# Second layer's attention: probabilities normalised before their transposition, value products with features on partitions, units from the longest to the shortest, gate tiles set between units

## The chip, the cores and the metric

The kernel runs on one core of one Trainium2 chip. The metric is the device time of one execution in microseconds (us). TensorE (PE) multiplies matrices, VectorE (DVE) and ScalarE (ACT) work on tiles, GpSimd (POOL) splits weights, and SyncE (SP) issues the weights' transfers. Each engine runs its own instructions in the order in which the program wrote them, and waits only on semaphores.

## The reference, cut to what matters

Six layers on a sequence of 512 tokens by 1024 features; the change touches the second one only, whose mixer is an attention with three groups of queries, keys and values (windows 128, 512 and 2048 with dilations 1, 4 and 16), 8 heads of 128 features, and one gate.

```python
def mixer_b(h, w_in, q_gain, k_gain, w_out):
    proj = h @ w_in
    n_qkv = 3 * N_B_GROUPS * B_WIDTH
    qkv = proj[..., :n_qkv].reshape(bsz, S, 3, N_B_GROUPS, B_HEADS, HEAD_DIM)
    z = proj[..., n_qkv:]
    for g, (window, dilation) in enumerate(B_PATTERNS):
        q = apply_partial_rotary(rms_norm(qkv[:, :, 0, g], q_gain[g]), cos, sin)
        k = apply_partial_rotary(rms_norm(qkv[:, :, 1, g], k_gain[g]), cos, sin)
        o, lse = dilated_window_attention(q, k, qkv[:, :, 2, g], window // dilation, dilation)
        ...
    wgt = jax.nn.softmax(jnp.stack(lses), axis=0)
    o = jnp.einsum('gbsh,gbshd->bshd', wgt, jnp.stack(outs))
    y = o.reshape(bsz, S, B_WIDTH).astype(h.dtype) * jax.nn.silu(z)
    return y @ w_out
```

The three groups' softmaxes, weighted by their own sums, are together one softmax over all the keys of the three groups, and that is how the kernel computes them: o = (sum of exp(s) v) / (sum of exp(s)). Then o is multiplied by silu(z) and projected.

## The kernel before

**The layer.** `mixer_b` exists once for each engine, written out in the engine's own order. It makes four passes (`i` = 0 to 3), each over two heads (`hh` = 0, 1). A pass first projects queries and keys (12 tiles of 128 features by 512 tokens, `tile_f`) and values (3 panels), from panels of weights that SP loads, ACT copies (`split`, L1178) and POOL subtracts (L319); each product is three matmuls (L504, L505, L506), which makes a tile of 24 matmuls. Then comes the part that the change touches; the next pass's projections follow directly behind it on PE.

**Units and groups.** A unit `u` is one head and one block `j` of 128 queries. It looks at `B_BLOCKS[j]` = 3, 6, 8, 10 blocks of 128 keys for j = 0, 1, 2, 3. `B_UNITS` lists the eight units of a pass, for each head j = 0, 1, 2, 3. `B_GROUPS` cuts each unit into groups of up to four key blocks: 3 | 4, 2 | 4, 4 | 4, 4, 2, so 16 groups `n` a pass.

**One unit, step by step.**

- PE `scores` (L712): queries by keys into three banks of PSUM, `psx` 4 to 6 in the program's numbers, of which there is one set. The next unit's scores wait until DVE has read them.
- DVE `scores` (L1941): adds the mask and takes the row maximum, PSUM to `PB` in SBUF, where units of even j lie at 0 and units of odd j at 1024; L1944 makes the negated maximum `nm`.
- ACT `exp` (L1359): exponential in place in `PB`, with the row sum in `stB`. DVE takes its reciprocal (L1946, `rcp`).
- PE `flip` (L725): transposes up to four blocks of a group into one bank; the banks follow `turn` = 7, 2, 3 by n modulo 3.
- The copy into `tmp` (`fe`): by DVE for even n (L1976), by ACT for odd n (L1406).
- PE `values` (L739): the products with `VB`, `tmp` being the stationary side, so that bank 0 gets queries on partitions and features in columns.
- DVE L1986 (`on`): multiplies the unit's 128x128 result by the reciprocal into `onB`. All units share bank 0, and the next unit's first `values` waits for it.
- PE `back` (L751): transposes `onB` into bank 1. When four units are there, DVE multiplies by the gate (L1951, `y`), ACT rounds (L1421) and DVE subtracts (L1790).

**The order.** PE's loop over n issues: the scores of unit u+1 where group n is the first of unit u; the flip of group n; the values of group n-2; `back` one step later. The scores of unit 0 and the two gate tiles (`z`, f = 0, 1, into banks 2 and 3) come ahead of the loop. DVE issues in the same loop: reduction, negation and reciprocal of unit u+1 (the last waits for ACT's exponential), the copy of group n, then `on`. ACT issues the exponential of unit u+1, then its copy. ACT has to load another table when it goes between Exp, Silu and Sqrt; Copy needs none. `ahead("B", "z", i)` on ACT splits a panel of the next pass, between the two Silu.

## Time and profile before

| what | value |
|---|---|
| median of 3 runs | 3388.53 us (3385.11 to 3389.82) |
| the profiled execution's own time | 3388.09 us |
| its span, first to last instruction | 3386.3 us |
| PE busy | 3201.2 us, 95% |
| DVE, ACT, POOL busy | 1671.2, 1081.4, 1564.2 us |
| the four stretches from the first scores to the next projection | 51.28, 52.93, 51.31, 52.92 us |

All durations below come from that one profiled execution. Its own time, 3388.09 us, is 1.8 us above its span and 0.44 us below the median of the runs. A row of the timeline gives start, length, engine, line, and in brackets how long the engine had been idle before it and what released it. A PE row's length holds the last matmul's way through the array, so the next instruction can start before it ends: the distance between two starts is what a step costs.

### The profile page before, as it was taken

What the parts mean: (1) busy time and instruction counts of PE and PEld (TensorE: products, weight loads), DVE (VectorE), ACT (ScalarE), POOL (GpSimd) and SP (SyncE); (2) the same over time, 40 slices, a digit from 0 to 9 for tenths busy, and PEclk for the clock granted to TensorE, in tenths of its full rate; (3) what the DMA queues carried; (4) which work ended last, traced back from release to release, by engine and by line L of the source; (5) the groups of instructions that cost most, each with busy time, mean ns of one, the idle gap of its engine ahead of it and who ended that gap; (6) DMA issues with size and microseconds to landing.
All of it is one profiled execution on the core that took longest, in us unless ns stands there. A gap on an engine that the chain in (4) does not pass through costs nothing.

```text
span 3386.3 us, 39299 instructions
## 1 busy us (share of the span) xinstructions
PE 3201.2 (95%) x16146; PEld 2636.2 (78%) x16146; DVE 1671.2 (49%) x2169; ACT 1081.4 (32%) x1423; POOL 1564.2 (46%) x1138
## 2 busy tenths in 40 slices
PE   6999999999999999999999799999999998889998
PEld 5988878787878788789887677766888676668886
DVE  5753474747373443535546466665222375741223
ACT  3221243333342332332212444444222332142221
POOL 3544475646473454444443411136554564445443
PEclk9999999999999999999999899999999999889998
DMA  4544421112121233345444111102233242023331
GB/s 143 172 162 139 146 98 64 63 63 66 60 75 51 87 100 89 98 135 177 149 150 134 59 42 38 50 30 95 90 98 100 75 160 89 14 69 93 100 100 62
DMA packets 278708, 320.03 MB, mean 95 GB/s; under 512 B 6771, under 2 KB 244994, under 8 KB 278339
## 3 DMA queue, kind: packets, MB, share of 16 engines
q1 hardware_dynamic: 239808, 245.38, 22.7%
q10 hardware_dynamic: 38722, 72.15, 6.3%
q8 instruction: 128, 2.10, 0.3%
q14 instruction: 50, 0.40, 0.0%
HBM read 311.22 MB, written 6.29 MB: 94 GB/s over the span
## 4 chain that ended last, share of the span: by engine, by line
PE 85%; DVE 8%; ACT 3%; issue 2%; POOL 1%; DMA 0%; ACTq 0%; SPq 0%; DVEq 0%; POOLq 0%
PE ps L504 24%; PE ps L505 24%; PE ps L506 24%; PE psx L935 2%; PE psx L712 1%; PE psx L695 1%; PE ps L739 1%; PE ps L967 1%; PE psx L504 1%; PE psx L505 1%; PE psx L506 1%; PE psx L673 1%; DVE PB L1941 1%; POOL Wl L319 1%; PE psx L640 1%
## 5 line engine op out<-in xcount | busy, mean ns | idle before, releaser
L319 POOL TENSOR_TENSOR Wl<-Wr,Wh 128x512 fp32r<-128x512 f32 x928 | 1276.3, 1406 | 1567.7 <-ACT Wh L1178 1567.7
L504 PE MATMUL ps<-Ah,Wh 128*128 128x512 f32 x2016 | 811.9, 403 | 31.8 <-DVE Al L1739 15.1
L506 PE MATMUL ps<-Ah,Wl 128*128 128x512 f32 x2016 | 789.2, 391 | 0.0
L505 PE MATMUL ps<-Al,Wh 128*128 128x512 f32 x2016 | 789.1, 391 | 0.0
L1178 ACT ACTIVATE Wh<-Wr 128x2048 fp32r<-128x2048 f32 x232 | 442.9, 1909 | 366.8 <-DMA Wr<-in_w_mlp_in_dram 110.2
L504 PEld LDWEIGHTS ps<-Ah,Wh 128*128 128x128 f32 x2016 | 381.1, 189 | 126.4 <-issue 39.2
L505 PEld LDWEIGHTS ps<-Al,Wh 128*128 128x128 f32 x2016 | 381.3, 189 | 86.2 <-issue 9.6
L506 PEld LDWEIGHTS ps<-Ah,Wl 128*128 128x128 f32 x2016 | 380.7, 189 | 80.8
L504 PE MATMUL ps<-Yh,Wh 128*128 128x512 f32 x1088 | 425.5, 391 | 1.7 <-DVE Yl L1790 1.7
L506 PE MATMUL ps<-Yh,Wl 128*128 128x512 f32 x1088 | 423.8, 389 | 0.0
L505 PE MATMUL ps<-Yl,Wh 128*128 128x512 f32 x1088 | 423.7, 389 | 0.0
L504 PE MATMUL ps<-Wh,Ah 128*128 128x256 f32 x960 | 278.3, 290 | 14.2 <-DVE Al L1739 11.8
L505 PE MATMUL ps<-Wl,Ah 128*128 128x256 f32 x960 | 273.8, 285 | 0.0
L506 PE MATMUL ps<-Wh,Al 128*128 128x256 f32 x960 | 273.7, 285 | 0.0
L504 PEld LDWEIGHTS ps<-Yh,Wh 128*128 128x128 f32 x1088 | 204.6, 188 | 44.5 <-DVE Yl L1790 2.2
L506 PEld LDWEIGHTS ps<-Yh,Wl 128*128 128x128 f32 x1088 | 204.4, 188 | 42.6
L505 PEld LDWEIGHTS ps<-Yl,Wh 128*128 128x128 f32 x1088 | 204.6, 188 | 42.0
L1834 DVE SCALAR_TENSOR_TENSOR macc<-modw,sc,macc 128x512 f32<-128x512 f32 x168 | 168.9, 1005 | 118.6 <-DMA modw<-in_w_mod_dram 112.1
L504 PEld LDWEIGHTS ps<-Wh,Ah 128*128 128x128 f32 x960 | 186.5, 194 | 16.9 <-issue 16.9
L505 PEld LDWEIGHTS ps<-Wl,Ah 128*128 128x128 f32 x960 | 186.6, 194 | 1.9 <-issue 1.9
L506 PEld LDWEIGHTS ps<-Wh,Al 128*128 128x128 f32 x960 | 186.4, 194 | 0.0
L1918 DVE RECIPROCAL rs<-rs 128x512 f32<-128x512 f32 x48 | 160.6, 3346 | 47.2 <-ACT rs L1353 47.1
(352 smaller groups left out, 3895.0 us busy)
## 6 DMA issues: line engine op xcount, KB each, us to landing
Wr<-in_a_w_in_dram SPq DMA_DIRECT2D x48, 1024.0 KB, 6.6
modw<-in_w_mod_dram ACTq DMA_DIRECT2D x96, 512.0 KB, 5.4
Wr<-in_b_w_in_dram SPq DMA_DIRECT2D x40, 1024.0 KB, 5.1
Wr<-in_w_mlp_in_dram SPq DMA_DIRECT2D x32, 1024.0 KB, 5.7
Wr<-in_w_mlp_out_dram SPq DMA_DIRECT2D x32, 1024.0 KB, 5.2
Wr<-in_a_w_out_dram SPq DMA_DIRECT2D x16, 1024.0 KB, 5.3
Wr<-in_c_w_in_dram SPq DMA_DIRECT2D x16, 1024.0 KB, 5.7
Wr<-in_attn_w_qkv_dram SPq DMA_DIRECT2D x12, 1024.0 KB, 5.1
```

The lines of the kernel that those rows point to most:

```text
L319: last = pool.tensor_tensor(E.Wl[:, s, part], E.Wr[:, s, part], E.Wh[:, s, part].bitcast(F32), ALU.subtract)
L504: pe.matmul(o, ah, bh, start=first, stop=False)
L505: pe.matmul(o, ah, bl, start=False, stop=False)
L506: return pe.matmul(o, al, bh, start=False, stop=last)
L640: m = pe.matmul(psx[:, 1, c:c + 1], t[:, r * P:(r + 1) * P], ones[:, 0:1], start=True, stop=True)
L673: m = pe.matmul(psx[:, 2 * f, t * P:(t + 1) * P], E.vst[:, f, t * P:(t + 1) * P], E.wsT[:, q, :], start=True, stop=True)
L695: pe.matmul(psx[:, 2 + r, :], ones[:], sq[:, r, :], start=True, stop=True).then_inc(*X.did("B", "ssq", i, t))
L712: m = pe.matmul(psf[:, pos * P:(pos + c) * P], QB[:, g, hh, j * P:(j + 1) * P], KB[:, g, hh, t * P:(t + c) * P], start=True, stop=True)
L935: m = pe.matmul(psf[:, c:c + k1 - k0], q[64 * r:64 * r + 64, h, j * P:(j + 1) * P], k[64 * r:64 * r + 64, h, k0:k1], start=True, stop=True)
L1178: act.activation(E.Wh[:, s, :], E.Wr[:, s, :], ACT.Copy).then_inc(*HI.did(p))
L1834: dve.scalar_tensor_tensor(t, w, E.sc2[:, k, who:who + 1], t, ALU.mult, ALU.add).then_inc(*V.did("mac", L, nb, who, k))
L1918: dve.reciprocal(rs[:, r, :], rs[:, r, :]).then_inc(*V.did())
```

## The change

- `B_UNITS` goes from j = 3 to j = 0 in each head: 10, 8, 6, 3 key blocks. The groups are now 4, 4, 2 | 4, 4 | 4, 2 | 3.
- A new function `weights` on DVE takes the reciprocal and multiplies the unit's part of `PB` (384 to 1280 columns) by it in place. `flip` waits for this instead of the exponential. It stands behind DVE's own copy in the loop.
- `values` exchanges its sides: `VB` is stationary, `tmp` moves, so the result has features on partitions and queries in columns, as `y` needs it. Each head has its own bank (`bank[hh]`), which `y` reads. `on`, `onB` and `back` are gone.
- The gate tile of the second head is computed behind the scores of unit 5 (where unit 4 begins) instead of ahead of the loop; its Silu stands there on ACT too. PE marks the gates' panel as used only then.

```diff
-B_UNITS = [(hh, j) for hh in range(2) for j in range(TT)]
+B_UNITS = [(hh, j) for hh in range(2) for j in reversed(range(TT))]
...
-            pe.wait_ge(*A.of("B", "exp", i, u))
+            pe.wait_ge(*V.of("B", "pn", i, u))
...
-            if q0 == 0:
-                into(0)
+            if q0 == 0 and u % TT == 0:
+                into(hh)
...
-                m = pe.matmul(bank[0][:, j * P:(j + 1) * P], tmp[:, n % 4, (pos % 4) * P:(pos % 4 + 1) * P],
-                              VB[:, g, t, hh * P:(hh + 1) * P], start=(pos == 0), stop=(pos == len(bl) - 1))
+                m = pe.matmul(bank[hh][:, j * P:(j + 1) * P], VB[:, g, t, hh * P:(hh + 1) * P],
+                              tmp[:, n % 4, (pos % 4) * P:(pos % 4 + 1) * P], start=(pos == 0), stop=(pos == len(bl) - 1))
...
-            for f in range(2):
-                tile_f(p, f, Ah, Al, (nb + f) % 4, ("B", "z", i, f), A.of("B", "z", i, f))
-            used(p)
-            whole = None
+            tile_f(p, 0, Ah, Al, nb % 4, ("B", "z", i, 0), A.of("B", "z", i, 0))
...
+                    if q0 == 0 and u == TT:
+                        tile_f(p, 1, Ah, Al, (nb + 1) % 4, ("B", "z", i, 1), A.of("B", "z", i, 1))
+                        used(p)
                     flip(i, n)
...
+    def gates(i, f):
+        act.wait_ge(*T.of("B", "z", i, f))
+        act.wait_ge(*X.of("B", "ssq", i, 10 + f))
+        act.activation(sq[:, f, :], ps[2 + f][:], ACT.Silu).then_inc(*A.did("B", "z", i, f))
...
-            for f in range(2):
-                act.wait_ge(*T.of("B", "z", i, f))
-                act.wait_ge(*X.of("B", "ssq", i, 10 + f))
-                act.activation(sq[:, f, :], ps[2 + f][:], ACT.Silu).then_inc(*A.did("B", "z", i, f))
-                if f == 0:
-                    ahead("B", "z", i)
+            gates(i, 0)
+            ahead("B", "z", i)
...
+                    if q0 == 0 and u == TT:
+                        gates(i, 1)
...
+
+        def weights(i, u):
+            j = B_UNITS[u][1]
+            w, po = B_BLOCKS[j] * P, 0 if j % 2 == 0 else 1024
             dve.wait_ge(*A.of("B", "exp", i, u))
             dve.reciprocal(stB[:, j, 3:4], stB[:, j, 2:3]).then_inc(*V.did("B", "rcp", i, u))
+            dve.wait_ge(*V.of("B", "rcp", i, u))
+            dve.tensor_scalar(PB[:, po:po + w], PB[:, po:po + w], stB[:, j, 3:4], None, ALU.mult).then_inc(*V.did("B", "pn", i, u))
...
-            dve.wait_ge(*X.of("B", "back", i, 4 * hh + 3))
             dve.wait_ge(*A.of("B", "z", i, hh))
-            dve.tensor_tensor(rs[:, hh, :], ps[1][:], sq[:, hh, :], ALU.mult).then_inc(*V.did("B", "yz", i, hh))
+            dve.tensor_tensor(rs[:, hh, :], ps[hh][:], sq[:, hh, :], ALU.mult).then_inc(*V.did("B", "yz", i, hh))
...
+                    if q0 == 0 and u + 1 < len(B_UNITS):
+                        weights(i, u + 1)
...
-                        dve.tensor_scalar(onB[:, u % 2, :], ps[0][:, j * P:(j + 1) * P], stB[:, j, 3:4], None,
-                                          ALU.mult).then_inc(*V.did("B", "on", i, u))
```

Where the second head begins. On PE before: L712 are scores, L725 flips, L739 values, L751 the transposition back. The scores here are those of the second head's units j = 1 and j = 2, the flip of three blocks is its unit j = 0.

```order
L739 MATMUL ps<-VB,tmp 128x128 x4
L751 MATMUL ps<-ident,onB 128x128
L712 MATMUL psx<-KB,QB 128x256 x3
L725 MATMUL ps<-ident,PB 128x128 x3
L739 MATMUL ps<-VB,tmp 128x128 x4
L712 MATMUL psx<-KB,QB 128x256 x2
L712 MATMUL psx<-KB,QB 128x128
L712 MATMUL psx<-KB,QB 128x384
L725 MATMUL psx<-ident,PB 128x128 x4
```

On PE in the changed kernel, where the second head begins: the scores are those of its unit j = 2, behind those of its unit j = 3. Then come the 24 matmuls of the gate tile, of which the first three are shown, and the first flip of unit j = 3 into the same bank, `ps3`.

```order
L739 MATMUL ps0<-tmp,VB 128x128 x4
L712 MATMUL psx<-KB,QB 128x256 x2
L712 MATMUL psx<-KB,QB 128x128
L712 MATMUL psx<-KB,QB 128x384
L504 MATMUL ps3<-Ah,Wh 128x512
L505 MATMUL ps3<-Al,Wh 128x512
L506 MATMUL ps3<-Ah,Wl 128x512
...
L725 MATMUL ps3<-ident,PB 128x128 x4
L739 MATMUL ps0<-tmp,VB 128x128 x2
L725 MATMUL psx<-ident,PB 128x128 x4
```

The transpositions back are gone. The two longest scores of the second head now follow each other with one flip of three blocks and one group of values between them, and the gate tile stands between the scores of j = 2 and the flips of j = 3.

DVE before, second head: its unit j = 1, its unit j = 2, and the two normalisations (L1986) that follow.

```order
L1941 ISA PB,stB<-psx,maskB 128x768
L1941 ISA stB 128x1
L1944 TENSOR_SCALAR stB<-stB 128x1
L1946 RECIPROCAL stB<-stB 128x1
L1976 COPY tmp<-ps 128x384
L1941 ISA PB,stB<-psx,maskB 128x1024
L1941 ISA stB 128x1
L1944 TENSOR_SCALAR stB<-stB 128x1
L1946 RECIPROCAL stB<-stB 128x1
L1986 TENSOR_SCALAR onB<-ps,stB 128x128
L1976 COPY tmp<-ps 128x256
L1986 TENSOR_SCALAR onB<-ps,stB 128x128
```

DVE in the changed kernel, from the start of a pass (L1930 is now the reduction, L1933 the negation, L1939 the reciprocal, L1971 the copy).

```order
L1930 ISA PB,stB<-psx,maskB 128x1280
L1930 ISA stB 128x1
L1933 TENSOR_SCALAR stB<-stB 128x1
L1939 RECIPROCAL stB<-stB 128x1
L1941 TENSOR_SCALAR PB<-PB,stB 128x1280
L1930 ISA PB,stB<-psx,maskB 128x1024
L1930 ISA stB 128x1
L1933 TENSOR_SCALAR stB<-stB 128x1
L1971 COPY tmp<-psx 128x512
L1939 RECIPROCAL stB<-stB 128x1
L1941 TENSOR_SCALAR PB<-PB,stB 128x1024
L1971 COPY tmp<-ps 128x256
```

The reciprocal, which waits for ACT, has moved behind the copy, and the new multiplication stands behind it; nothing on DVE reads a unit's result any more until `y`.

ACT in the changed kernel, where the second head begins (L1345 exponential, L1351 Silu, L1395 copy, L1410 the rounding in `y`).

```order
L1345 ACTIVATE PB,stB<-PB,stB 128x1280
L1395 ACTIVATE tmp<-ps 128x384
L1345 ACTIVATE PB,stB<-PB,stB 128x1024
L1351 ACT_TABLE_LOAD
L1351 ACTIVATE sq<-ps 128x512
L1395 ACTIVATE tmp<-psx 128x512
L1410 ACTIVATE Yh<-rs 128x512
L1345 ACT_TABLE_LOAD
L1345 ACTIVATE PB,stB<-PB,stB 128x768
```

Two table loads a pass are new here; before, all of a pass's Silu stood ahead of the loop.

## Rows read from the trace of the kernel before

**Rows 1.** The four stretches on PE: length, busy (instructions), granted clock, DMA share, GB/s.

```profile
553.81:605.09 51.28, 44.12 (x278) 1.00 0.13 42
716.85:769.78 52.93, 45.77 (x278) 0.97 0.13 41
881.52:932.83 51.31, 44.14 (x279) 1.00 0.13 42
1044.57:1097.49 52.92, 45.76 (x279) 0.97 0.12 41
```

**Rows 2.** One window of the second stretch, same columns.

```profile
754.00:759.00 5.00, 4.90 (x19) 0.66 0.00 0
```

**Rows 3.** Timeline of PE, first stretch: start, length, line, operation, [idle before].

```profile
565.45 1.46 PE L712 MATMUL psx<-KB,QB 128*128 128x256 f32 x6
...
574.45 1.06 PE L739 MATMUL ps<-VB,tmp 128*128 128x128 f32 x8
575.34 0.27 PE L751 MATMUL ps<-ident,onB 128*128 128x128 f32 x1
575.45 0.60 PE L725 MATMUL ps<-ident,PB 128*128 128x128 f32 x4
...
577.72 0.63 PE L725 MATMUL ps<-ident,PB 128*128 128x128 f32 x4 [0.55 <-ACT PB L1359]
...
585.63 1.97 PE L712 MATMUL psx<-KB,QB 128*128 128x256 f32 x8
587.44 0.60 PE L725 MATMUL psx<-ident,PB 128*128 128x128 f32 x4
...
591.07 0.94 PE L739 MATMUL ps<-VB,tmp 128*128 128x128 f32 x6 [2.36 <-DVE onB L1986]
...
597.81 0.63 PE L725 MATMUL ps<-ident,PB 128*128 128x128 f32 x4 [1.22 <-ACT PB L1359]
...
604.97 0.30 PE L751 MATMUL ps<-ident,onB 128*128 128x128 f32 x1 [0.53 <-DVE onB L1986]
```

**Rows 4.** Timeline of DVE, same stretch.

```profile
587.82 1.22 DVE L1941 CUSTOM_DVE_ANT_0 PB<-psx,maskB 128x1024 f32<-128x1024 f32 x1 [0.42 <-PE psx L712]
...
589.09 0.15 DVE L1944 TENSOR_SCALAR stB<-stB 128x1 f32<-128x1 f32 x1
590.55 0.16 DVE L1946 RECIPROCAL stB<-stB 128x1 f32<-128x1 f32 x1 [1.31 <-ACT PB L1359]
590.66 0.35 DVE L1986 TENSOR_SCALAR onB<-ps,stB 128x128 f32<-128x128 f32 x1
```

**Rows 5.** Timeline of ACT, same stretch.

```profile
589.27 1.15 ACT L1359 ACTIVATE PB<-PB,stB 128x1024 f32<-128x1024 f32 x1 [2.54 <-DVE stB L1944]
```

**Rows 6.** DVE by form: shapes, count | busy us, mean ns | idle.

```profile
L1941 DVE CUSTOM_DVE_ANT_0 PB<-psx,maskB 128x1280 f32<-128x1280 f32 x8 | 11.9, 1492 | 4.4 <-PE psx L712 4.2
...
L1941 DVE CUSTOM_DVE_ANT_0 PB<-psx,maskB 128x768 f32<-128x768 f32 x8 | 7.7, 958 | 53.3 <-PE psx L712 53.3
...
L1976 DVE COPY tmp<-ps 128x512 f32<-128x512 f32 x8 | 5.5, 691 | 7.2 <-PE ps L725 7.2
```

**Rows 7.** Groups of ACT by form, same columns.

```profile
L1359 ACT ACTIVATE PB<-PB,stB 128x768 f32<-128x768 f32 x8 | 7.5, 934 | 18.1 <-DVE stB L1944 18.1
...
L1392 ACT ACTIVATE sq<-ps 128x512 f32<-128x512 f32 x8 | 4.8, 598 | 22.2 <-PE ps L506 22.2
```

**Rows 8.** Line L2139, fifth layer: a multiplication in place, ns min/median/max.

```profile
L2139 DVE TENSOR_SCALAR rs<-rs,stD x32: 589/620/1587, 1950.1 to 2250.3; 128x768 f32<-128x768 f32 x32
```

**Rows 9.** Timeline of POOL, first stretch: the split of a panel.

```profile
562.69 4.99 POOL L319 TENSOR_TENSOR Wl<-Wr,Wh 128x512 fp32r<-128x512 f32 x4 [9.23 <-ACT Wh L1178]
```

**Rows 10.** Timeline of ACT, start of the second layer: a table load.

```profile
433.73 1.28 ACT L1195 ACT_TABLE_LOAD   x1 [0.44 <-PE psx L569]
435.03 0.26 ACT L1195 ACTIVATE rc<-psx,eps 128x4 f32<-128x4 f32 x1
```

More of the change, by code:

```diff
@@ L738, in values @@
                 g, t = bl[pos]
[L739 to L740 removed]
+                m = pe.matmul(bank[hh][:, j * P:(j + 1) * P], VB[:, g, t, hh * P:(hh + 1) * P],
+                              tmp[:, n % 4, (pos % 4) * P:(pos % 4 + 1) * P], start=(pos == 0), stop=(pos == len(bl) - 1))
             m.then_inc(*X.did("B", "pv", i, n))
[L742 to L753 removed]
+            if q0 + 4 >= len(bl) and u % TT == TT - 1:
+                emptied[hh] = V.of("B", "yz", i, hh)
         for i in range(4):
@@ L788, in mixer_b @@
                         scores(i, u + 1)
+                    if q0 == 0 and u == TT:
+                        tile_f(p, 1, Ah, Al, (nb + 1) % 4, ("B", "z", i, 1), A.of("B", "z", i, 1))
+                        used(p)
                     flip(i, n)
-                ready, whole = whole, None
                 if n >= 2:
-                    whole = values(i, n - 2)
-                if ready is not None:
-                    back(i, ready)
-            back(i, whole)
+                    values(i, n - 2)
             X.also("B", "end", i)
@@ L1406, in mixer_b @@
                         act.activation(tmp[:, n % 4, 0:w * P], tb[:, 0:w * P], ACT.Copy).then_inc(*A.did("B", "fe", i, n))
-                if whole is not None and B_UNITS[whole][1] == TT - 1:
+                if whole is not None and whole % TT == TT - 1:
                     y(i, B_UNITS[whole][0])
@@ L1976, in mixer_b @@
                         dve.tensor_copy(tmp[:, n % 4, 0:w * P], turn[n % 3][:, 0:w * P]).then_inc(*V.did("B", "fe", i, n))
-                ready, whole = whole, None
+                    if q0 == 0 and u + 1 < len(B_UNITS):
+                        weights(i, u + 1)
+                if whole is not None and whole % TT == TT - 1:
+                    y(i, B_UNITS[whole][0])
+                whole = None
                 if n >= 2:
                     u, q0 = B_GROUPS[n - 2]
-                    hh, j = B_UNITS[u]
-                    if q0 + 4 >= B_BLOCKS[j]:
+                    if q0 + 4 >= B_BLOCKS[B_UNITS[u][1]]:
                         dve.wait_ge(*X.of("B", "pv", i, n - 2))
-                        dve.wait_ge(*V.of("B", "rcp", i, u))
-                        if u >= 2:
-                            dve.wait_ge(*X.of("B", "back", i, u - 2))
-                        dve.tensor_scalar(onB[:, u % 2, :], ps[0][:, j * P:(j + 1) * P], stB[:, j, 3:4], None,
-                                          ALU.mult).then_inc(*V.did("B", "on", i, u))
                         whole = u
-                if ready is not None and B_UNITS[ready][1] == TT - 1:
-                    y(i, B_UNITS[ready][0])
             y(i, 1)
```

20 lines of the change are left out of this document (5 added, 15 removed).

## The prediction

> **What bounds the kernel now.** PE is busy 95% of the span, so I read first where it is not. The busy time by stretch shows the second layer's attention as four like stretches, one for each pass, from the first scores to the next projection: 208.44 us together, with PE busy 44.1 of 51.3 us in an undisturbed one [rows 1]. The projections between them are the same before and after, and PE hardly waits there, so what a stretch loses or gains reaches the end in full. Two of the four are 1.6 us longer than the others at a mean granted clock of 0.97 [rows 1]. In the second, the clock is 0.66 of full over the 5 us that follow a wait of 2.4 us, so for most of that window it was at 1.2 instead of 2.4 GHz [rows 2]. The same wait left the first and third stretch at full clock.
>
> Inside a stretch I take PE's timeline, for what a step costs (distance of starts) and for what ended each wait. Per 128x128 value product: four in 0.89 us, 0.222 each. A transposition costs 0.11, forth or back. Score products of 256 columns: 1.81 us for a unit of eight key blocks, so 0.45 each [rows 3]. A stretch then holds 54 value products (12.0), 54 flips (5.9), 8 transpositions back (0.9), two gate tiles (11.0: from 553.81 to 565.45, less 0.67 for the first unit's scores, three products of 0.222) [rows 1, 3] and scores of twice 0.67, 1.35, 1.81 and 2.25 (12.2): 42.0 us of work. The other 9.3 us are waits, together with what each wait costs beyond its gap, since a result leaves the array about 0.2 us after the next instruction could have started.
>
> The largest waits have three sources. First, the normalisation `on` stands on DVE behind the next unit's reduction and reciprocal: before the values at 591.07 PE waits 2.36 us, because L1986 starts only at 590.66, behind a reciprocal that waited 1.31 us for ACT [rows 3, 4]. Second, unit j = 3 comes last in each head, and its flips wait for its exponential (0.55 and 1.22) with little other work left [rows 3]. Third, the end: the last transposition back waits 0.53 for `on` [rows 3].
>
> **The change part by part, per stretch.**
>
> *Removed on PE:* eight transpositions back, 8 x 0.11 = 0.9 us. *Removed on DVE:* eight L1986 and the waits for them, the 2.36 and the 0.53 above among them. The value products with exchanged sides are again 128x128 by 128x128 with one weight load each: 0, as nothing in the rows tells the sides apart.
>
> *Added on DVE:* a multiplication in place of 384 to 1280 columns per unit, behind the reciprocal. The trace of before has none in this layer; the nearest is L2139, in place, f32, a scalar per partition, 768 columns: 0.59 at best, 0.62 in the middle, 1.59 at worst [rows 8]. I take 0.62, and by its slope against one of its fixed costs (about 0.2, like the tiny operations here, 0.15 to 0.16 [rows 4]) 0.40, 0.62, 0.76 and 0.90 us for 3, 6, 8 and 10 blocks. The bounds are half of this and 2.6 times it (1.59 for 0.62). One of the eight falls into the split on POOL, which starts about when ACT has done its part of it, 9 us into the stretch, and lasts 5 us [rows 9]; I give that one the difference of worst and middle, 1.0 us.
>
> *Moved:* I walked the new order through all three engines with these steps. Between engines I used what the timeline shows: scores to reduction 0.38 (587.44 to 587.82); 1.27 from reduction to negation at 1024 columns, 1.54 and 1.00 at 1280 and 768 by their means; negation to exponential 0.18; exponential to reciprocal 1.28 at 1024 columns (589.27 to 590.55), 1.06 at 768 [rows 3 to 7]. The same walk through the old order gives 50.8 us where the trace has 51.3, so it misses 0.5 us, which I add again below. In the new order these waits of PE are left:
>
> - Values of the first group, 1.40. DVE copies that group behind the reduction of unit 1: 0.38 + 1.27 + 0.12 for the negation + 0.73 for the copy and its handing over, less 1.10 for the ten flips beside it. PE waits 1.40 where it waited about as much (behind the reduction of j = 1) before.
> - First flip of each head's unit j = 1, 0.59, twice. Scores to reduction 0.38, reduction 1.00, to the exponential 0.18, exponential 1.06, reciprocal 0.17, multiplication 0.62 and 0.08 to PE: 3.49, less 2.90 of flips, values and the scores of j = 0 beside it.
> - Scores of unit 5, 0.80. There is one set of score banks: 0.38 + 1.54 + 0.11 for the reduction of the 1280 columns of unit 4, less 0.33 (three flips) and 0.90 (values) between the two scores.
> - First flip of the second head, 0.82. It goes into bank 3, where the gate tile was just made, so it waits for the tile's way out (0.20) and the Silu (0.60 and its handing over, 0.62) [rows 7].
> - The last flip, 0.19, for the multiplication of unit 7.
>
> Together 4.4 us. The gate tile in the middle (5.5 us) covers the whole chain reduction, exponential, reciprocal and multiplication of units 4 and 5, which are the two longest. The longest unit of the first head is covered by the first gate tile. The last unit has only three blocks, and behind the last values PE goes straight into the next pass; bank 0 was read long before, and bank 1 is wanted only one tile (5.5 us) later.
>
> *Added on ACT:* two table loads a stretch, 1.28 each. The one before the second Silu starts behind the exponential of unit 5 and lies beside the gate tile. The one before the exponential of unit 6 ends 0.6 us before its input. Without that cover each would cost up to 1.3. What is queued behind the middle Silu on ACT is the odd copies; the first of them is wanted 1.5 us after it. The panel of the gates is marked as used some 20 us later, and SP waits for that to load the third panel of the next pass; it is split only after the first tile of that pass, some 20 us after the mark. So nothing there.
>
> What a table load costs beside its row is where the Trainium skill speaks against the change. The row: load at 433.73, 1.28 long, and the next ACTIVATE starts at 435.03, 0.02 behind it [rows 10]. The Trainium skill (ScalarE: Activation LUTs, What ACT_TABLE_LOAD costs) gives 1283 ns and a drain of 1380 ns on top, 2.66 us in all. By the row a stretch is 46.4 us; by the page it would be some 2.8 us more, as ACT would then reach the exponentials of units 1 and 6 and the middle Silu too late. The trace disagrees with that drain, so the sum goes by the row.
>
> **The sum.** Work 42.0 - 0.9 = 41.1; waits 4.4; the 0.5 that the walk misses; and 0.5 for the one multiplication beside POOL (of its 1.0 us the walk shows 0.5 reaching the flip): 46.4 us (46.5 before rounding the steps, 46.4 by the walk). Four stretches are 185.6 against 208.4: 22.8 us less. Of that 3.6 is transpositions, 16 waits, and 3.2 the clock, as the longest wait is now 1.4 us and I expect no stretch at 1.2 GHz. The profiled execution took 3388.1 us, so 3365.3; it lies 0.4 below the median of the runs, hence **3365.5 us** or a little more.
>
> **The rivals.**
>
> *The multiplication is slower (0.12).* DVE multiplies at twice the assumed length throughout, through the contention that L2139's worst row shows or because it runs slower on this tile. For: 1.59 exists [rows 8]. Against: POOL works only 5 us of the stretch [rows 9]. The walk gives 1.9 to 2.4 us more a stretch: 3373 to 3375; at 2.5 times it is 3381.
>
> *A table load holds ACT for twice its row (0.05).* Then ACT is late at three places as above, some 2.6 us a stretch: 3376.
>
> *The clock still falls (0.08).* It fell after waits of 2.4 us in two of four stretches [rows 1, 2]. The new waits are shorter, but the 0.80 and the 0.82 stand within one gate tile of each other. At 1.6 us a stretch: 3369 in two, 3372 in all four.
>
> *More is gained (0.06).* The missed 0.5 us belongs to `on` and goes with it, and the multiplication does not meet POOL: 45.5 a stretch, 3361.5; with a multiplication at half length 44.7, so 3358.5.
>
> *The waits only move (0.04).* PE's waits stay 9 us a stretch, now for the multiplication and the Silu, and only the transpositions go: 3384.5.
>
> *Slower (0.03).* The multiplication lies in series: nothing covers it, since scores run one unit ahead only and DVE holds it behind a reduction. Reciprocal and multiplication are then 8 x 0.84 = 6.7 us a stretch, with 0.8 for the Silu, against 0.9 for the transpositions and 0.5 at the end: 6.1 x 4 = 24 us, 3412. It decides from the point at which more than a fifth of the 6.7 us is uncovered and the new order saves nothing else. For: flips wait for exponentials even now. Against: half of the multiplications have a gate tile or a long unit's values beside them.
>
> **How the numbers follow.** The forecast's own case (0.62) reaches from 3361 to 3369. A measurement of this kernel tells about 0.2% (6.8 us) from no change. Range 3359 to 3374: it takes in the forecast, the clock, the larger gain but for its end, and half of the slower multiplication; left out are the rest of that, the table load, the moved waits and the slower case, some 0.2. Faster by over 0.2%: 0.93, all cases but the last two. Within: 0.04. Slower: 0.03.
>
> **What the new profile would show.** The four stretches, again from first scores to the next projection, at 46 to 47 us each and clock 1.00; no wait of PE over 1.5 us; the multiplication of 768 columns at 0.6 and of 1280 at 0.9; the first flip behind the middle gate tile waiting for ACT's Silu, about 0.6 by the gap; the two new table loads followed at once by work or by a wait for another engine. I am wrong if value products cost more than 0.222, if the multiplications take over 1.5 times the assumed, or if the flips of the long units wait for them.

## The result, and the profile after

| what | before | changed kernel |
|---|---|---|
| median of the runs | 3389.18 us (3385.11 to 3392.52, 4 runs) | 3360.39 us (3359.89 to 3361.26, 4 runs) |
| the profiled execution's own time | 3388.09 us | 3360.60 us |
| its span | 3386.27 us | 3358.84 us |
| the four stretches together | 208.44 us | 183.87 us |
| the rest of the span | 3177.84 us | 3174.97 us |

The ratio is 0.9915, with a 95% interval from 0.9904 to 0.9927: 0.85% faster, 28.8 us. Timed twice more against the kernel before, the changed kernel gave 0.9923 and 0.9913 (below). Of the 27.4 us by which the two spans differ, 24.6 lie in the four stretches where 22.8 were forecast, and 2.9 lie outside them, in code that did not change.

The four stretches of the changed kernel on PE: start and end, length, busy time (instructions), granted clock, DMA share, GB/s. They answer to [rows 1].

```profile
553.49:599.46 45.97, 42.08 (x270) 1.00 0.15 47
711.20:757.19 45.99, 42.10 (x271) 1.00 0.14 47
868.93:914.89 45.96, 42.07 (x271) 1.00 0.14 47
1026.63:1072.59 45.96, 42.06 (x271) 1.00 0.15 47
```

All four are now alike and at full clock. An undisturbed stretch loses 5.3 us (51.28 to 45.97), and the second and fourth lose 1.65 us more each, which was the clock. PE's busy time falls by 2.0 us a stretch and its idle time by 3.3 (from 7.2 to 3.9). There is one profile of the kernel before, so how often its stretches fall to the lower clock is known from that execution alone.

PE's timeline in the first stretch of the changed kernel (start, length, line, operation, [idle before <- what ended it]). Each wait inside the stretch is here, to be held against [rows 3].

```profile
563.36 0.82 PE L725 MATMUL ps<-ident,PB 128*128 128x128 f32 x6
565.44 1.13 PE L739 MATMUL ps<-tmp,VB 128*128 128x128 f32 x8 [1.26 <-DVE tmp L1971]
566.40 1.46 PE L712 MATMUL psx<-KB,QB 128*128 128x256 f32 x6
568.28 0.63 PE L725 MATMUL psx<-ident,PB 128*128 128x128 f32 x4 [0.41 <-DVE PB L1941]
568.75 1.06 PE L739 MATMUL ps<-tmp,VB 128*128 128x128 f32 x8
569.64 0.60 PE L725 MATMUL ps<-ident,PB 128*128 128x128 f32 x4
...
571.59 0.63 PE L725 MATMUL ps<-ident,PB 128*128 128x128 f32 x4 [0.23 <-DVE PB L1941]
...
578.21 1.97 PE L712 MATMUL psx<-KB,QB 128*128 128x256 f32 x8 [0.60 <-DVE stB L1930]
...
586.35 0.65 PE L725 MATMUL ps<-ident,PB 128*128 128x128 f32 x4 [0.69 <-ACT sq L1351]
...
594.52 0.63 PE L725 MATMUL ps<-ident,PB 128*128 128x128 f32 x4 [0.67 <-DVE PB L1941]
...
597.53 2.17 PE L739 MATMUL ps<-tmp,VB 128*128 128x128 f32 x18
```

Six waits are left, 3.87 us, the longest 1.26; before there were ten, 7.05 us, the longest 2.36. The last 18 records (nine value products) run without a wait into the next projection, which starts at 599.46. A value product costs what it cost: 568.75 to 569.64 is 0.89 for four, as in [rows 3].

DVE's multiplications, by form of tile (shapes, count | busy us, mean ns | idle before):

```profile
L1941 DVE TENSOR_SCALAR PB<-PB,stB 128x1024 f32<-128x1024 f32 x8 | 9.3, 1159 | 0.3
...
L1941 DVE TENSOR_SCALAR PB<-PB,stB 128x1280 f32<-128x1280 f32 x8 | 7.1, 887 | 0.3
...
L1941 DVE TENSOR_SCALAR PB<-PB,stB 128x768 f32<-128x768 f32 x8 | 5.0, 620 | 0.3
...
L1941 DVE TENSOR_SCALAR PB<-PB,stB 128x384 f32<-128x384 f32 x8 | 3.4, 420 | 0.3
```

[rows 8] had a time for 768 columns only, 0.62 us, and it is met. The mean of 1024 columns is longer than that of 1280: it mixes two lengths, 0.75 and 1.56. The timelines show why. DVE, the first head's unit j = 2 and then the second head's:

```profile
566.38 0.16 DVE L1939 RECIPROCAL stB<-stB 128x1 f32<-128x1 f32 x1 [1.08 <-ACT PB L1345]
566.57 1.56 DVE L1941 TENSOR_SCALAR PB<-PB,stB 128x1024 f32<-128x1024 f32 x1
...
587.84 0.75 DVE L1941 TENSOR_SCALAR PB<-PB,stB 128x1024 f32<-128x1024 f32 x1
```

POOL, at the time of the first of them: the whole split, then its third and its fourth instruction alone.

```profile
563.87 5.40 POOL L319 TENSOR_TENSOR Wl<-Wr,Wh 128x512 fp32r<-128x512 f32 x4 [10.68 <-ACT Wh L1164]
...
566.32 1.26 POOL L319 TENSOR_TENSOR Wl<-Wr,Wh 128x512 fp32r<-128x512 f32 x1
...
567.55 1.72 POOL L319 TENSOR_TENSOR Wl<-Wr,Wh 128x512 fp32r<-128x512 f32 x1
```

The split of a weight panel runs from 563.87 to 569.27. The multiplication inside it takes 0.81 us longer, and the split takes 5.40 us, where it took 4.99 before [rows 9]. The multiplication starts during the split's third instruction and ends at 568.13, 0.55 us behind that instruction's end (567.58). The fourth instruction, which starts before the multiplication ends, takes 1.72 us instead of 1.26.

ACT in the same stretch, with three of its four table loads. Those at 583.48 and 590.69 are new; the fourth, at 559.28, stands ahead of the first Silu, as before.

```profile
563.81 1.28 ACT L1345 ACT_TABLE_LOAD   x1
565.10 1.15 ACT L1345 ACTIVATE PB<-PB,stB 128x1024 f32<-128x1024 f32 x1
...
583.48 1.28 ACT L1351 ACT_TABLE_LOAD   x1
585.70 0.60 ACT L1351 ACTIVATE sq<-ps 128x512 f32<-128x512 f32 x1 [0.94 <-PE ps L506]
...
590.69 1.28 ACT L1345 ACT_TABLE_LOAD   x1
592.50 0.94 ACT L1345 ACTIVATE PB<-PB,stB 128x768 f32<-128x768 f32 x1 [0.52 <-DVE stB L1933]
```

Behind both new loads ACT waits for another engine (PE's gate tile, DVE's negation), so they cost nothing. Behind the one at 563.81 the exponential follows 0.01 us after the load's end.

### The profile page after: what moved, and what is told of

Its sections match the earlier page's. It is cut to its first block, busy times and chain, and to the rows that moved or that the text cites. A ratio compares the mean times of both kernels' runs of the same rounds, so it can differ in the third digit from the quotient of the medians.

```text
span 3358.8 us, 39171 instructions
## 1 busy us (share of the span) xinstructions
PE 3187.1 (95%) x16114; PEld 2626.7 (78%) x16114; DVE 1681.8 (50%) x2169; ACT 1092.1 (33%) x1431; POOL 1564.4 (47%) x1138
## 3 DMA queue, kind: packets, MB, share of 16 engines
q1 hardware_dynamic: 239808, 245.38, 22.8%
## 4 chain that ended last, share of the span: by engine, by line
PE 85%; DVE 8%; ACT 3%; issue 1%; POOL 1%; DMA 1%; ACTq 0%; SPq 0%; POOLq 0%; DVEq 0%
PE ps L504 24%; PE ps L505 24%; PE ps L506 24%; PE psx L921 2%; PE psx L695 1%; PE ps L953 1%; PE psx L504 1%; PE psx L505 1%; PE psx L506 1%; PE ps L739 1%; PE psx L673 1%; PE psx L712 1%; POOL Wl L319 1%; ACT Wh L1164 1%; PE psx L640 1%
```

## The experiments

Two questions were open: which part of the change brings the gain, and which of the waits that are left is worth what. For each variant the expectation gives a length of the stretch, from the prediction's way of adding steps and waits, and the trace gives the measured one. "Stretch" below is the first of the four, unless another is named.

### The parts alone

**norm_order** keeps all of the change but the place of the second gate tile, which goes back ahead of the loop with its Silu:

```diff
-            tile_f(p, 0, Ah, Al, nb % 4, ("B", "z", i, 0), A.of("B", "z", i, 0))
+            for f in range(2):
+                tile_f(p, f, Ah, Al, (nb + f) % 4, ("B", "z", i, f), A.of("B", "z", i, f))
+            used(p)
...
-                    if q0 == 0 and u == TT:
-                        tile_f(p, 1, Ah, Al, (nb + 1) % 4, ("B", "z", i, 1), A.of("B", "z", i, 1))
-                        used(p)
...
             ahead("B", "z", i)
+            gates(i, 1)
...
-                    if q0 == 0 and u == TT:
-                        gates(i, 1)
```

> The changed kernel with both gate tiles ahead of the loop again (normalisation and order changed, gates as before). Chain theory: stretches 47.0 us, at full clock, 3367 to 3369 us, so the gates' place is worth 1.0 to 1.1 us a stretch, with PE waiting about 0.9 (first flip of the second head) and 1.3 (flip of its j = 1) in place of 0.8 for the Silu and 0.6. Queue theory: the same as norm_only. Order theory: the same as order_only less 3.6 us.

**norm_only** is norm_order with the old order of the units, so the multiplication and the exchanged value products alone:

```diff
-B_UNITS = [(hh, j) for hh in range(2) for j in reversed(range(TT))]
+B_UNITS = [(hh, j) for hh in range(2) for j in range(TT)]
```

> The changed kernel with the units in the old order (j = 0 to 3) and both gate tiles ahead of the loop: probabilities normalised before the flip, sides of the value products exchanged, no transposition back. Chain theory (the three parts help each other; each step waits by its own chain): the multiplication now lies between the exponential and the flips of the longest unit, which comes last in each head, so PE waits 1.7 and 4.3 us there; a stretch is 49.7 us against 51.3, so 6 us less in all and 3379 to 3388 us, depending on the clock after the 4.3 us wait. Queue theory (the time went with L1986 and the shared bank, the order is a detail): stretches near 47, 3365 to 3370. Order theory (longest first brings the gain): 3385, only the 3.6 us of transpositions.

**order_only** is the kernel before with the longest units first, and the normalisation `on` where it was:

```diff
-B_UNITS = [(hh, j) for hh in range(2) for j in range(TT)]
+B_UNITS = [(hh, j) for hh in range(2) for j in reversed(range(TT))]
...
-            if j == TT - 1:
+            if u % TT == TT - 1:
...
```

> The kernel before with its units from j = 3 to j = 0 in each head, nothing else. Chain theory: no gain, stretches 51.9 us (0.6 longer than before), since L1986 of the long unit stands behind two reductions and the first copy behind the reduction of 1024 columns: waits of 2.8 us ahead of the first values and again ahead of the second head's; 3388 to 3395 us. Queue theory: as before, 3388. Order theory: 3370, most of the gain.

| kernel | ratio to before (95%) | four stretches | their mean clock | sum |
|---|---|---|---|---|
| norm_only | 0.9988 (0.9979 to 0.9997) | 51.95, 52.21, 51.96, 52.04 | 0.93 in each | 208.2 |
| order_only | 1.0018 (1.0008 to 1.0028) | 54.52, 53.16, 54.51, 53.00 | 0.94, 0.97, 0.94, 0.97 | 215.2 |
| norm_order | 0.9925 (0.9911 to 0.9940) | 46.48, 46.47, 46.47, 46.47 | 1.00 in each | 185.9 |
| the whole change (after_again) | 0.9923 (0.9908 to 0.9938) | 45.94, 45.96, 45.95, 45.96 | 1.00 in each | 183.8 |

The medians are 3388.06 us for norm_only, 3396.54 for order_only and 3363.50 for norm_order. So neither half is worth anything alone: norm_only stays within 0.2% of before, order_only is about 0.2% slower, and both together save 22.6 us in the stretches. The queue theory (norm_only near 47 us) and the order theory (most of the gain in order_only) both failed. The gate tile in the middle is worth 2.1 us more in the stretches, too little for the medians of the runs to show (3363.50 for norm_order, 3363.85 with it).

A good part of this is the clock, by an estimate from the stretches' mean clock. All of order_only's loss is: its stretches fell once or twice each, where the kernel before fell in two of four, and at 1.65 us a fall [rows 1] they would be 51.2 to 51.5 us at full clock, as an undisturbed stretch of before. norm_only would be about 49.0 (worked out below), so 2.3 us a stretch shorter than before. By these estimates the order alone brings nothing, the multiplication and the exchanged sides alone 9 us in the four stretches, and both together 19 us, with another 3.3 us of clock. The halves help each other, and each alone also leaves waits behind which the clock fell. The traces show which waits.

norm_only, PE and then DVE, at the last unit of the second head (j = 3, ten blocks):

```profile
597.23 1.08 PE L725 MATMUL ps<-ident,PB 128*128 128x128 f32 x4 [4.10 <-DVE PB L1939]
```

```profile
592.79 1.48 DVE L1928 CUSTOM_DVE_ANT_0 PB<-psx,maskB 128x1280 f32<-128x1280 f32 x1
...
594.32 0.15 DVE L1931 TENSOR_SCALAR stB<-stB 128x1 f32<-128x1 f32 x1
595.99 0.16 DVE L1937 RECIPROCAL stB<-stB 128x1 f32<-128x1 f32 x1 [1.52 <-ACT PB L1344]
596.19 0.89 DVE L1939 TENSOR_SCALAR PB<-PB,stB 128x1280 f32<-128x1280 f32 x1
```

The longest unit comes last: its reduction, exponential, reciprocal and multiplication lie in series from 592.79 to 597.08, and PE has nothing left to do beside them. It waits 4.10 us (4.3 expected). Around the end of that wait the clock falls, in all four stretches of this profile; PE in three windows (length, busy, granted clock):

```profile
595.00:600.00 5.00, 2.77 (x13) 0.62 0.00 0
...
597.00:602.00 5.00, 4.77 (x23) 0.50 0.01 3
...
600.00:605.00 5.00, 5.00 (x34) 0.69 0.01 3
```

PE worked the 2.77 us up to 600.00 at half clock, and about 3.1 of the five behind (a mean of 0.69), and so lost about 2.9 us, by this estimate. Without that the stretch would be 49.0 us. The expectation of 49.7 knew no clock; it held the 0.5 us of the prediction's sum, of which more below. The profile is of the longer kind of run: of the ten, six took 3388.0 to 3389.3 us at a mean clock of 0.972 or 0.973 and four 3381.3 to 3382.8 us at 0.975, so in those the clock need not have fallen in all four.

order_only, PE at its two longest waits:

```profile
571.62 1.63 PE L739 MATMUL ps<-VB,tmp 128*128 128x128 f32 x8 [2.73 <-DVE tmp L1976]
...
591.68 0.94 PE L739 MATMUL ps<-VB,tmp 128*128 128x128 f32 x6 [2.71 <-DVE onB L1986]
```

and DVE ahead of the first of them:

```profile
569.25 0.15 DVE L1944 TENSOR_SCALAR stB<-stB 128x1 f32<-128x1 f32 x1
570.72 0.16 DVE L1946 RECIPROCAL stB<-stB 128x1 f32<-128x1 f32 x1 [1.31 <-ACT PB L1359]
570.80 0.67 DVE L1976 COPY tmp<-psx 128x512 f32<-128x512 f32 x1
```

The copy that PE waits for stands behind a reciprocal that waits 1.31 us for ACT, although it needs nothing of it. With `on` in its place behind the reduction of the next unit, the wait of 2.36 us of [rows 3] stays too, now as 2.71. The two waits were expected (2.8 us each, a stretch of 51.9). The clock behind them was not, and with it the median of 3396.54 us lies above the expected 3388 to 3395.

One thing these runs leave open: the first of these waits would also go if only the reciprocal were put behind the copy, where the change has it, with `on` kept. No run has that with the new order, so what the early normalisation gives beyond this better place of the reciprocal is not separated.

### What is left in the stretch

**bank1** puts the middle gate tile into bank 1, which is free there until the second head's first values. The first flip behind it then does not wait for the Silu:

```diff
-                        tile_f(p, 1, Ah, Al, (nb + 1) % 4, ("B", "z", i, 1), A.of("B", "z", i, 1))
+                        tile_f(p, 1, Ah, Al, 1, ("B", "z", i, 1), A.of("B", "z", i, 1))
...
-            act.activation(sq[:, f, :], ps[2 + f][:], ACT.Silu).then_inc(*A.did("B", "z", i, f))
+            act.activation(sq[:, f, :], ps[2 - f][:], ACT.Silu).then_inc(*A.did("B", "z", i, f))
```

> The changed kernel with its middle gate tile in bank 1, which is the second head's own result bank and empty until that head's first values, instead of bank 3, into which the next flip goes; the Silu reads it there. Chain theory: PE's 0.69 us gap ahead of the first flip of the second head goes and nothing takes its place, since the first values of that head come 2.2 us later and the Silu is out after 0.8: stretches 45.1 to 45.2 us instead of 46.0, some 3.3 us less in all (3357 to 3360 us). Rival (the Silu is late for something else as well): the wait moves to the first values or to the odd copy on ACT, stretches stay 46.0.

Measured: stretches of 45.07, 45.06, 45.06 and 45.04 us. The wait of 0.69 is gone and the stretch is 0.91 shorter, so this wait cost about 0.2 more than its gap. The median is 3358.03 us, the ratio to before 0.9906 (0.9891 to 0.9921).

**split_moved** has ACT copy the next pass's panel later, ahead of the exponential of the first unit of the second head, so that POOL's split leaves the multiplication of the first head's j = 2 alone:

```diff
             gates(i, 0)
-            ahead("B", "z", i)
...
+                    if q0 == 0 and u == TT - 1:
+                        ahead("B", "z", i)
...
```

> The changed kernel with ACT's split of a weight panel (1.9 us, which starts POOL's 5 us) taken from behind the first Silu and put ahead of the exponential of unit 4, where ACT is idle for 4.3 us; no work changed. In the changed kernel the multiplication of unit 1 (1024 columns) took 1.56 us beside POOL's split and the same one of unit 5, without POOL, 0.75. Contention theory: unit 1 falls to 0.75 and the multiplication that now meets POOL (unit 4, 1280 columns) rises from 0.89 to up to 1.9, covered by the gate tile. PE's wait of 0.42 ahead of the second unit's flip goes and the next one rises from 0.23 to 0.6: stretches 45.5 us, 2 us less in all. Rival (the 1.56 belongs to the place, not to POOL): unit 1 stays at 1.56, stretches 46.0.

DVE and POOL in that kernel, times from its own start; the second POOL row is the split's last instruction alone:

```profile
566.39 0.75 DVE L1942 TENSOR_SCALAR PB<-PB,stB 128x1024 f32<-128x1024 f32 x1
...
579.86 1.50 DVE L1942 TENSOR_SCALAR PB<-PB,stB 128x1280 f32<-128x1280 f32 x1
```

```profile
575.70 4.97 POOL L319 TENSOR_TENSOR Wl<-Wr,Wh 128x512 fp32r<-128x512 f32 x4 [22.21 <-ACT Wh L1164]
...
579.38 1.29 POOL L319 TENSOR_TENSOR Wl<-Wr,Wh 128x512 fp32r<-128x512 f32 x1
```

The contention moved with the split: the multiplication of 1024 columns is back at 0.75, and that of 1280, now beside POOL, goes from 0.89 to 1.50. It ends 0.69 us behind the split's last instruction. No instruction of the split comes after it, and the split takes 4.97 us, as without a multiplication beside it. It costs nothing there, because the gate tile covers it. The stretch is 45.68 us, 0.29 less. The wait of 0.41 at 568.28 is gone, and the one of 0.23 behind it has grown to 0.55. The runs do not show the gain: the median is 3365.87 us (ratio 0.9926, 0.9909 to 0.9942), with a rest of the span of 3180.3 us in the profile, at the long end of what is found below.

**all_three** has both and a third: PE flips the first group ahead of the scores of unit 1, and DVE copies it ahead of that unit's reduction.

```diff
                     u, q0 = B_GROUPS[n]
+                    if n == 0:
+                        flip(i, 0)
                     if q0 == 0 and u + 1 < len(B_UNITS):
...
-                    flip(i, n)
+                    if n:
+                        flip(i, n)
...
-                    if q0 == 0 and u + 1 < len(B_UNITS):
+                    if n and q0 == 0 and u + 1 < len(B_UNITS):
                         scores(i, u + 1)
...
+                    if n == 0:
+                        scores(i, 1)
```

> The changed kernel with the gate tile in bank 1, the split moved as in split_moved, and the first unit's first flip and its copy ahead of the scores and the reduction of unit 1 on PE and DVE (PE waited 1.26 us for that copy, which stood behind the reduction of 1024 columns). Chain theory: of the six waits of 3.9 us a stretch the 1.26, the 0.69 and the 0.42 go, the 0.23 becomes 0.6: stretches 44.3 us, 6.5 to 7 us less than the changed kernel in all, 3353 to 3357 us. Rival (the wait for the copy moves to the next scores or to the odd copy on ACT, which stands behind the exponential of unit 1): 45.0 to 45.3.

> all_three again, on the chip and in the rounds of after_five: stretches 44.3 each, 6.6 us below after_five by the stretches; with a rest that varies by some 3 us from run to run the medians should differ by 4 to 10 us. If the moved steps did no more than shift waits, the medians are equal.

PE in its first stretch:

```profile
560.68 0.60 PE L725 MATMUL psx<-ident,PB 128*128 128x128 f32 x4
561.11 1.90 PE L712 MATMUL psx<-KB,QB 128*128 128x256 f32 x8
562.85 0.82 PE L725 MATMUL ps<-ident,PB 128*128 128x128 f32 x6
563.50 1.06 PE L739 MATMUL ps<-tmp,VB 128*128 128x128 f32 x8
...
567.03 0.63 PE L725 MATMUL psx<-ident,PB 128*128 128x128 f32 x4 [0.92 <-DVE PB L1945]
```

The values at 563.50 do not wait any more; in exchange the flip at 567.03 waits 0.92. The stretch is 44.32 us on the mean, 1.65 less than the change's. The expected length is met, the expected waits are not: four are left, 0.92, 0.23, 0.60 and 0.67 us, where the 0.92 was not foreseen and the 0.23 was to become 0.6. So the agreement of the length is in part luck. Two series of runs gave 3355.73 us (0.9897, 0.9882 to 0.9912) and 3356.82 us (0.9897, 0.9883 to 0.9910). The stretches are 6.5 us shorter in all, and the second median is 4.5 us below that of the changed kernel in the same series (3361.29, below): the fastest version here, though against the changed kernel itself its gain is below the 0.2% (6.8 us) that a measurement tells.

### The multiplication's own price

**mult_twice** multiplies a second time, by one:

```diff
-            dve.tensor_scalar(PB[:, po:po + w], PB[:, po:po + w], stB[:, j, 3:4], None, ALU.mult).then_inc(*V.did("B", "pn", i, u))
+            dve.tensor_scalar(PB[:, po:po + w], PB[:, po:po + w], stB[:, j, 3:4], None, ALU.mult).then_inc(*V.did("B", "pn0", i, u))
+            dve.wait_ge(*V.of("B", "pn0", i, u))
+            dve.tensor_scalar(PB[:, po:po + w], PB[:, po:po + w], 1.0, None, ALU.mult).then_inc(*V.did("B", "pn", i, u))
```

> The changed kernel with a second multiplication in place (by 1.0) behind each of the eight of a stretch, 5.4 us more of DVE a stretch; the result is the same. Chain theory: the multiplications of the units with a gate tile behind them are covered, those of units 2, 3, 6 and 7 are not: a stretch is 2.6 to 2.9 us longer (48.6 to 48.9), 3371 to 3376 us, longer if the waits bring the clock down. Rival A (DVE has room, multiplications are hidden): 46.0 and 3361 to 3364. Rival B (all in series): 5.4 a stretch, 3382 to 3385.

**no_mult** leaves the division out, so that its output is not divided by the sums: the flips wait for the reciprocal alone. It was run once, 3358.30 us, and is used for its stretches only.

```diff
-            dve.reciprocal(stB[:, j, 3:4], stB[:, j, 2:3]).then_inc(*V.did("B", "rcp", i, u))
-            dve.wait_ge(*V.of("B", "rcp", i, u))
-            dve.tensor_scalar(PB[:, po:po + w], PB[:, po:po + w], stB[:, j, 3:4], None, ALU.mult).then_inc(*V.did("B", "pn", i, u))
+            dve.reciprocal(stB[:, j, 3:4], stB[:, j, 2:3]).then_inc(*V.did("B", "pn", i, u))
```

> The changed kernel without the multiplication by the reciprocal: the attention's output stays undivided, the flips wait for the reciprocal alone. It prices what the eight multiplications cost a stretch. Chain theory: the waits ahead of the flips (0.42, 0.23, 0.67) go, the others (1.26 for the copy, 0.60 for the score banks, 0.69 for the Silu) stay: stretches 44.1 to 44.7 us against 46.0, so 1.3 to 1.9 us of 5.8 us of multiplications reach the end. Rival (they are all covered): 46.0.

Without the multiplication the stretches are 44.17, 44.52, 44.15 and 44.16 us: all eight together cost 1.8 us of a stretch. The 0.36 us more of the second is another wait of PE, 0.95 us instead of 0.60, not the clock. The multiplications' own time is 6.2 us a stretch (the rows by form, 24.8 us over four), so some seven tenths of it lie beside PE's work. With the multiplication twice the stretches are 50.08, 49.45, 49.44 and 49.44, so the second set costs 3.5 us: less of it is covered. That is more than the 2.6 to 2.9 expected. By the gaps of the second stretch the extra waits stand ahead of the first flips of the first head's j = 2 (2.08 instead of 0.42) and j = 1 (0.83 instead of 0.23) and of the second head's j = 1 (1.51 instead of 0.67) and j = 0 (0.41, new), 3.5 us in all. The largest was the one that the expectation had no term for. The median is 3379.14 us, the ratio to before 0.9965 (0.9952 to 0.9978). Where both multiplications fall beside POOL, in PE's and DVE's timelines of its first stretch:

```profile
569.93 0.63 PE L725 MATMUL psx<-ident,PB 128*128 128x128 f32 x4 [2.09 <-DVE PB L1943]
```

```profile
566.55 1.56 DVE L1941 TENSOR_SCALAR PB<-PB,stB 128x1024 f32<-128x1024 f32 x1
568.15 1.64 DVE L1943 TENSOR_SCALAR PB<-PB 128x1024 f32<-128x1024 f32 x1
```

Behind this wait of 2.09 us the first stretch also lost some clock (50.08 against 49.44), the other three behind the same wait did not. The rival "the multiplication is slower" forecast 1.9 to 2.4 us a stretch for twice the length. Doubled by a second instruction it is 3.5 us, of which 1.7 at the place beside POOL. So the rival was priced too low, and its condition is not met: in the changed kernel one of eight is longer than assumed.

### The part outside the stretches

**after_again** and **after_five** are the changed kernel, unaltered, in two other series of runs.

> The changed kernel again, as a measure of what repeats: 3360 to 3361 us, the four stretches 46.0 us each at clock 1.00. Outside of the four stretches the first profile was 2.9 us shorter than the kernel before. If that belongs to the change it comes again at the same places; if it is the clock of other layers it comes at other places or not.

> The changed kernel beside all_three_five on one chip, for the difference of the two and for what lies outside of the four stretches: stretches 46.0 each, 3360 to 3364 us, the rest of the span between 3174 and 3181 us as in the profiles so far. If the rest belonged to the change, it would be at most 3175.3 here as in its first two profiles.

Their stretches are 183.81 and 183.87 us together, as in the first profile, their medians 3363.85 us (ratio 0.9923, 0.9908 to 0.9938) and 3361.29 us (0.9913, 0.9900 to 0.9927). The rest of the span is 3174.97, 3175.28 and 3176.34 us. Over all 13 profiles of all kernels, with the same code there, it goes from 3174.2 (all_three) to 3181.1 (bank1), and the two of all_three alone differ by 5.3 (3174.2 and 3179.4). The projections between the stretches are 335.2 us in all of them, so it lies in the other layers. It goes with the clock: the five profiles with a rest under 3177 us (the three of the changed kernel, norm_order and all_three) have a mean granted clock of 0.977 over the whole span, the other eight, from 3177.7 us up, 0.972 to 0.976. One place: PE at the start of the third layer, behind a wait of 2.38 us that is there in each kernel (length, busy, granted clock), of before and of the changed kernel:

```profile
1150.80:1157.00 6.20, 6.19 (x15) 0.51 0.00 0
```

```profile
1125.90:1132.10 6.20, 6.18 (x21) 0.73 0.00 0
```

The same instructions behind the same wait run at 1.2 GHz for almost the whole of the window in one execution and for about half of it in the other. But this does not look like mere chance from run to run. Over the same 6.2 us the clock is 0.50 or 0.51 in the kernel before, norm_only and order_only, and 0.62 to 0.77 in the ten profiles of the other kernels, the changed one (0.73, 0.74, 0.62) among them. So at this place a difference comes again with the change, of 0.7 to 1.4 us (0.11 to 0.23 of 6.2), although the code there is the same; why, no run shows. after_five's rest of 3176.34 us is above the 3175.3 that it should not have passed if the rest belonged to the change. With one profile of the kernel before, the 2.9 us of the 27.4 between the two spans can't be divided further. By the medians the changed kernel is 28.8, 26.3 and 30.6 us faster in its three series, each time more than the 24.6 of the stretches, and where the runs without a profile gain that is not known. The stretches of the changed kernel repeat to 0.05 us from profile to profile.

## Why the prediction held, point by point

- **The sum.** Forecast 3365.5 us, measured 3360.4, inside the range of 3359 to 3374 and near its lower end. The profiled execution was forecast at 3365.3 and took 3360.6. Of these 4.7 us, 1.7 are in the stretches (185.6 forecast, 183.87 measured) and the other 2.9 in the rest of the span, which the prediction took as unchanged.
- **The mis-sized term: "0.5 that the walk misses".** The walk missed 0.5 us in the old order, and I added that again to the new one. It is not there: 41.1 of work, 4.4 of waits and 0.5 of contention are 46.0 us, and 45.97 was measured. The expectations of the first runs still held it (norm_order 47.0, measured 46.47). Those of the second series start from the measured 46.0, so they test the steps alone: bank1 45.1 to 45.2 (45.06), split_moved 45.5 (45.68), all_three 44.3 (44.32), and later no_mult 44.1 to 44.7 (44.16). The first half of the rival "more is gained" gave the missed 0.5 to `on`. Whether it belongs there or elsewhere in the old order was not separated: in norm_only and order_only the clock lies over it.
- **Work and transpositions.** A value product with exchanged sides costs 0.222, as before, and the 0.9 us of transpositions are gone. Right. The scores were taken a little too long: a unit of eight key blocks costs 1.81 in the row that was read and 1.73 in the changed kernel, where PE comes to it without a break (starts at 561.19 and 562.92).
- **The waits.** Forecast against measured gaps: first values 1.40, 1.26; first flip of unit j = 1 in each head 0.59 and 0.59, 0.23 and 0.67; scores of unit 5 0.80, 0.60; first flip of the second head 0.82, 0.69; last flip 0.19, none. A further one, 0.41, is the multiplication beside POOL. Together 4.4 forecast (and the contention's 0.5 beside it), 3.87 measured with that. The forecast figures are meant to hold the 0.2 that a wait costs beyond its gap, so they should lie above the gaps. All do but one: the flip of j = 1 in the second head, 0.67 by the gap and so 0.9 in all where 0.59 was forecast. That and the scores, taken too long, work against each other, so the 46.0 is closer than its parts. Every wait that was forecast large has the releaser that was named. One of the prediction's own signs of being wrong did appear, the flip of a long unit waiting for its multiplication (the 0.41), at the place where the contention was forecast.
- **The multiplication.** Forecast 0.40, 0.62, 0.76 and 0.90 us, measured 0.42, 0.62, 0.75 and 0.89. One row of another layer and a fixed cost read from tiny operations were good enough.
- **The contention with POOL.** One of the eight was forecast 1.0 us longer, 0.5 of it reaching PE; it is 0.81 longer. Taking it away (split_moved) gives back 0.29, since the next flip's wait takes over part of it. The term was 0.2 too large. The Trainium skill (SBUF — State Buffer, "SBUF: two separate sides") says that GpSimd and a VectorE operation in a 2-port mode take a shared pair of ports in turn, each for a whole instruction, with no sharing. The trace agrees: 1.56 against 0.75 and 1.50 against 0.89, only beside POOL's split, and the delays of 0.81 and 0.61 are shorter than one of the split's four instructions (about 1.25 us, a quarter of 4.99). Both multiplications end 0.55 and 0.69 us behind the end of the instruction beside which they started, and only a split instruction that starts before a multiplication has ended is longer (1.72 against 1.26). In which mode the multiplication runs, no run shows.
- **The table loads.** Right: the row's 1.28 us and nothing behind it (565.10 against 563.81 + 1.28), and the two new ones beside waits. The Trainium skill (ScalarE: Activation LUTs, What ACT_TABLE_LOAD costs) adds a drain of 1380 ns; the trace does not agree, as that exponential follows its load at once.
- **The clock.** Right for the stretches: all four at 1.00, which returned 3.3 us where 3.2 were forecast. No stretch of the changed kernel, whose longest wait is 1.26, fell in three profiles. Behind waits of 2.1 to 2.7 us it fell at some places and not at others (once in the four stretches of mult_twice, behind one or both such waits in each of order_only), and behind the 4.10 of norm_only in each.
- **Reason for the gain.** The prediction spoke of the waits of `on` and of the order as separate sources. The experiments show that they are not: order alone +6.8 us in the stretches, multiplication and exchanged sides alone -0.3, both -22.6, and by the estimates at full clock about 0, -9 and -19. The prediction's argument was made for the whole change and so did not need this, but a reader who took it for a sum of two gains would be wrong.
- **The gate tile.** The expectation of norm_order priced its place at 1.0 to 1.1 us a stretch; it measured 0.5. Moving it also brings unit 1's multiplication into POOL's split: in norm_order all eight multiplications have their short lengths, and PE does not wait at that flip. By split_moved this explains 0.29 of the missing 0.5 to 0.6; the other 0.2 to 0.3 stays open.

## What to carry to other kernels

Here the normalisation ahead of the transposition and the longest unit first belong together. With the longest unit first, its chain of reduction, exponential, reciprocal and multiplication has other work beside it. With the division ahead of the transposition, VectorE has nothing left to do with the result of a single unit, so no result waits there behind the next unit's exponential. Try a reordering together with the change that makes it possible, judge neither by its run alone, and look at the clock of both before comparing their lengths. And before adding an instruction to VectorE, look where GpSimd works: the same multiplication beside GpSimd keeps PE waiting 0.41 us in one place and nothing under the gate tile.

## What the runs showed of the hardware

- A wait of 2.4 us is not followed by the same clock each time: two of four like stretches fell [rows 1, 2], and behind the same wait of 2.38 us at the start of the third layer the clock over 6.2 us was 0.50 to 0.77 in the 13 profiles. The layers whose code did not change took up to 7 us (0.2%) more in one profile than in another.
- The table load starts before the wait of the instruction that it belongs to: at 583.48 it runs while PE still computes the tile that the Silu reads, and ends 0.94 us before the Silu can start. Here both new loads lay in such waits and cost nothing.
- Beside GpSimd's split VectorE's in-place multiplication takes 1.56 instead of 0.75 us, and 1.50 instead of 0.89. The split loses only where one of its instructions follows: 5.40 instead of 4.99 us in the changed kernel, but 4.97 in split_moved, where the multiplication meets its last one.
